# Experts: the down weights of an expert are loaded ahead of the next expert's up weights

## The edit

In the loop over experts on the SP queue, the load of expert e's down weights is moved between the loads of expert e+1's gate and up weights. The waits that belong to each load go with it.

```diff
             sp.wait_ge(hg_full, 16)
             load_gate_up(1)
             with sp.Fori(1, E - 1) as e:
-                load_gate_up(e + 1)
+                load_gate_up(e + 1, which=(0,))
                 load_down(e)
+                load_gate_up(e + 1, which=(1,))
             sp.wait_ge(g_lo, 2 * E)
             sp.dma_start(g_raw, a["w_down_rows"][E - 1]).then_inc(wg_full, 16)
```

## The computation

```python
def grouped_top2_moe(h, w_router, b_router, w_gate, w_up, w_down):
    probs = jax.nn.softmax((h @ w_router).astype(jnp.float32) + b_router, axis=-1)
    ...
    y = jnp.zeros_like(h)
    for e in range(N_EXPERTS):          # 16
        a = jax.nn.silu(h @ w_gate[e]) * (h @ w_up[e])      # 1024 x 512 each
        y = y + combine[..., e:e + 1] * (a @ w_down[e])     # 512 x 1024
    return y
```

## Where the time went without the edit

| | |
|---|---|
| time, median of 3 (lowest to highest) | 1112.24 us (1111.05 to 1112.33) |
| profiled execution: its own time, its span | 1112.31 us, 1110.2 us |
| mean granted TensorE clock | 0.98 |
| busy share of the span: PE, weight load, DVE, ACT, POOL | 96%, 82%, 64%, 44%, 11% |
| moved in each of slices 31 to 38 of 40 (832.7 to 1054.7 us) | 386 to 410 GB/s, DMA engines 90% busy or more |
| loads of gate, up, down weights: count, size, median from issue to landing | 16 each, 2048 KB, 11.4, 11.7, 11.7 us |

### Profiler output for the unedited kernel

How to read it: one execution, slowest core, us unless ns; L and a number is a source line. 1 busy time by engine, 2 the same in 40 slices (tenths; PEclk the granted TensorE clock), 3 DMA queues, 4 the chain that set the end, 5 groups by cost and what they waited for, 6 DMA issues and landing times.

```text
span 1110.2 us, 15629 instructions
## 1 busy us (share of the span) xinstructions
PE 1063.7 (96%) x5836; PEld 907.8 (82%) x5837; DVE 708.2 (64%) x1007; ACT 483.3 (44%) x607; POOL 121.7 (11%) x136
## 2 busy tenths in 40 slices
PE   5999999999999999899999999989999999999996
PEld 1589889999999999577889988867888888778773
DVE  4899895621122112577866557668478888888887
ACT  0631121123233222323542120264468888888864
POOL 3000000000000000000002110010224223233110
PEclk9999999999999999999999999869999999999999
DMA  8956433212222251304530062464779999999974
GB/s 331 359 186 220 171 118 122 79 39 96 76 77 76 75 153 41 121 20 103 180 152 1 1 249 97 165 224 157 284 263 386 387 409 386 409 389 410 390 221 189
DMA packets 40638, 216.73 MB, mean 195 GB/s; under 512 B 3689, under 2 KB 16725, under 8 KB 28425
## 3 DMA queue, kind: packets, MB, share of 16 engines
q1 hardware_dynamic: 34345, 194.81, 45.4%
q0 software_dynamic: 5664, 19.09, 6.7%
q10 hardware_dynamic: 580, 2.15, 0.6%
HBM read 194.98 MB, written 21.05 MB: 195 GB/s over the span
## 4 chain that ended last, share of the span: by engine, by line
PE 69%; DMA 14%; DVE 8%; ACT 4%; issue 3%; SPq 1%; DVEq 0%; ACTq 0%; POOLq 0%
PE bank L1080 18%; PE bank L1082 18%; PE bank L1081 18%; DMA z<-w_down_rows 9%; PE bank L1205 2%; DMA z<-w_up_rows 2%; DMA z<-x_cols 2%; PE bank L1219 2%; DVE d_hl L1999 2%; ACT d_hl L918 1%; PE bank L1071 1%; PE bank L1221 1%; PE bank L1140 1%; PE bank L1532 1%; DVE u_hl L1999 1%
## 5 line engine op out<-in xcount | busy, mean ns | idle before, releaser
L1080 PE MATMUL bank<-hT_hi,w_hl 128*128 128x320 f32 x704 | 218.5, 310 | 0.0
L1081 PE MATMUL bank<-hT_lo,w_hl 128*128 128x320 f32 x704 | 217.6, 309 | 0.0
L1082 PE MATMUL bank<-hT_hi,w_hl 128*128 128x320 f32 x704 | 217.5, 309 | 0.0
L1572 DVE TENSOR_TENSOR w_hl<-r,w_hl 128x1024 fp32r<-128x1024 f32 x52 | 63.2, 1222 | 138.6 <-ACT w_hl L745 138.6
L1080 PEld LDWEIGHTS bank<-hT_hi,w_hl 128*128 128x128 f32 x704 | 132.1, 188 | 6.1 <-issue 6.0
L1081 PEld LDWEIGHTS bank<-hT_lo,w_hl 128*128 128x128 f32 x704 | 132.1, 188 | 0.0
L1082 PEld LDWEIGHTS bank<-hT_hi,w_hl 128*128 128x128 f32 x704 | 132.1, 188 | 0.0
L745 ACT ACTIVATE w_hl<-r 128x1024 fp32r<-128x1024 f32 x52 | 54.2, 1053 | 92.9 <-PE bank L1082 92.9
L1999 DVE TENSOR_TENSOR g_hl<-z,g_hl 128x2048 fp32r<-128x2048 f32 x32 | 72.0, 2288 | 12.6 <-ACT g_hl L918 12.6
L1999 DVE TENSOR_TENSOR d_hl<-z,d_hl 128x2048 fp32r<-128x2048 f32 x30 | 67.4, 2289 | 19.6 <-ACT d_hl L918 19.5
L1999 DVE TENSOR_TENSOR u_hl<-z,u_hl 128x2048 fp32r<-128x2048 f32 x32 | 72.1, 2290 | 8.3 <-ACT u_hl L918 8.2
(11 more groups left out here) (377 smaller groups left out, 2292.4 us busy)
## 6 DMA issues: line engine op xcount, KB each, us to landing
z<-w_gate_rows SPq DMA_DIRECT2D x16, 2048.0 KB, 11.4
z<-w_up_rows SPq DMA_DIRECT2D x16, 2048.0 KB, 11.7
z<-w_down_rows SPq DMA_DIRECT2D x16, 2048.0 KB, 11.7
r<-w_in_blocks SPq DMA_DIRECT2D x26, 1024.0 KB, 4.8
z<-w_ada_blocks SPq DMA_DIRECT2D x8, 2048.0 KB, 8.3
r<-w_ada_blocks SPq DMA_DIRECT2D x4, 1024.0 KB, 8.2
r<-w_a SPq DMA_DIRECT2D x1, 4096.0 KB, 13.7
z<-w_out_halves SPq DMA_DIRECT2D x2, 2048.0 KB, 7.9
```

Of the source, the lines that this page charges most:

```text
L1080: MM(dst, sta(0), mov(0), start=start, stop=False)
L1081: MM(dst, sta(0), mov(1), start=False, stop=False)
L1082: return MM(dst, sta(1), mov(0), start=False, stop=stop)
L1572: V.tensor_tensor(w[:, f % 2, 1], raw[f // 2][:, :, (f % 2) * P:(f % 2 + 1) * P], w[:, f % 2, 0].bitcast(F32), ALU.subtract).then_inc(w_lo, 1)
```

## On the chip

| | before | after |
|---|---|---|
| time, median (lowest to highest) | 1112.13 us (1111.05 to 1112.33, 4 runs) | 1189.63 us (1185.36 to 1192.24, 4 runs) |
| profiled execution: its own time, its span | 1112.31, 1110.2 us | 1185.36, 1183.2 us |
| mean granted TensorE clock of the profiled execution | 0.98 | 0.96 |

A forecast was written before the change was run, and what follows sets the result against it. The prediction took a closed round of loads and splits as the bound: 11.5 + 11.4 = 22.9 us, 4.5 more than 18.39; eleven rounds add 49 us to 1112 us, giving 1161 us, range 1143 to 1178.

The forecast's parts named there:

- The mechanism: Expert loop, SP queue: down loads go out no earlier, up is held back 5.66 us to the same moment, behind 2 MB.
- The term for the splits: ScalarE and VectorE in the expert loop: from up's arrival to the end of the down splits, 11.4 us a round.
- The term that was mis-sized: Expert loop, down and up issued together until up arrives: two loads 10.5 us, about 11.5 with row gathers and row adds.
- ahead of the first down load and behind the last: Both ends of the expert loop: little added, as first experts have slack and the last up load leads into the same tail.
- The 1 us for row gathers: Expert loop transfers: row gathers and row adds beside the two loads raise 10.5 us to about 11.5 us.
- TensorE's gaps: TensorE in the expert loop: it idles before the up matmuls in the longer round; no size given.
- The strongest way to be wrong: Expert loop: transfers alone set the round, their order is neutral, time stays 1112 us; chance 0.07 for within 0.2%.

## Review

### Why the prediction was right in direction and too small

**The cause of the slowdown, 1112 to 1190 us.** The change puts the up load behind the down load. ScalarE and VectorE still split gate of e+1, then up of e+1, then down of e, so raw buffers are freed in that order; a down load cannot go out before the down splits have ended, and in the queue's program order an up load behind it cannot either. One closed round results: down and up issued together, up's arrival, up splits, down splits, the next pair. It takes 24.78 us where a round took 18.41 before, and the 6.37 us more, eleven times, are 70.1 us of the 73.0 us by which the profiled span grew. Two runs take it apart. With up held back to the same moment but sent ahead of down, the kernel took 1131.32 us with a round of 20.30 us: the late issue alone is worth 1.89 us a round, the 2 MB ahead of up the other 4.48. With only half of the down weights loaded in the loop, ahead of up, the round was 22.24 us and the time 1160.63 us.

**The mechanism was forecast.** The prediction said that down would not be loaded any earlier, that up would wait until the down splits end, and that ScalarE, which takes up first, would leave an early down load lying. In the trace the pair goes out 0.16 us after the down splits end, and the down splits follow the up splits without waiting for down.

**The term for the splits was right.** The prediction put 11.4 us from up's arrival to the end of the down splits; in the changed kernel's round from 941 us it is 11.28 us (954.82 to 966.10).

**The term that was mis-sized: from the end of the down splits to up's arrival.** The prediction took two loads at the loop's 400 GB/s, 10.5 us, with about 1 us for row gathers, 11.5 us in all. In the round from 941 us it took 13.9 us (0.16 to the first issue, 0.42 to the second, 13.3 to up's landing), and with the median landing of 12.8 us it is 13.4 us. The round came out at 24.78 instead of 22.9 us, and eleven times the missing 1.9 us are 21 us of the 24 us by which the profiled execution exceeded the forecast. Another 3.0 us lie ahead of the first down load and behind the last (-2.1 and +5.1), where the prediction added little.

What it left out is the start of a queue that has run empty. Its rate came from a loop whose queue always had another load in flight (395 GB/s from 840 to 1040 us). After the change the queue runs empty while the splits run (70 GB/s from 959.8 to 966.0), so each pair starts on an idle queue. There 2 MB took 7.7 us and, with half of the down weights loaded, 1 MB 5.1 us, which is 2.6 us per MB, close to the rate used, and roughly 2.5 us that do not shrink with the size. About 1 us of these is ahead of the data: in the round from 941 us no packet of the queue starts in the first 0.92 us after the issue. Where the rest lies is not shown. The Trainium skill, "DMA: Bandwidth & Descriptors", section "Anatomy of one DMA — SWDGE (gpsimd) path", gives about 2.0 us fixed plus the bytes at 436 GB/s for DMAs that GpSimd issues, another kind of queue. The two sizes here agree with that form, with a somewhat larger fixed part and a somewhat lower rate.

The 1 us for row gathers was about right. In the changed kernel's last pair, the only one that no gather follows, up landed after 12.0 us; with a gather 4.5 us behind the pair it was 12.5 to 13.0 us, with one 2.0 to 2.3 us behind 13.3 to 13.5 us. Without a gather it is still 12.6 us from the end of the splits to up's arrival, 2.1 more than the 10.5 us forecast for the two loads; that rests on one pair.

**The other explanation of that size fell.** The gate load goes out 6 us after the pair and might have shared the transfer rate. Held back until up had landed, it left up's landing (12.9 against 12.8 us) and the round (24.78 us) as they were, at 1187.27 us. The Trainium skill, same page, section "Queues, rings and completion order", says that each DMA engine takes one ring's descriptors in order. These landings agree with it.

**TensorE's gaps and clock are a consequence.** TensorE now stands idle 4.72 us ahead of the up matmuls (from the transposes at 953.86 to 959.18). Granted clock of the stretches around it:

```profile
954.50:959.10 4.60, 0.00 (x0) 0.94 0.87 374
959.10:961.80 2.70, 2.62 (x6) 0.50 0.00 0
961.80:966.50 4.70, 4.70 (x23) 0.98 0.68 108
```

(us, PE busy and count, granted clock, DMA share, GB/s.) The first six matmuls after the gap ran at a granted clock of 0.50, the lower level of 1.2 GHz, 0.43 us apart instead of 0.23. With 16 of a round's up matmuls left out the kernel took 1195.26 us and the round 25.26 us, no shorter than the 24.78 us of the change alone, so this sits in slack.

**The strongest way to be wrong did not come.** Had the transfers alone set the round, their order would have been neutral at 1112 us. They did not: the mean rate fell from 395 GB/s (840 to 1040 us, before) to 299 GB/s (865 to 1110 us, after), because loads waited for splits and splits for loads.

**What stays open.** The profiled execution was the fastest of four (1185.36 us); the others took 1189.33 to 1192.24 us. Where those 4 to 7 us lie is not shown, and the sum above explains the profiled one. An estimate from its rounds: had the eight whose row gather goes out 4.5 us behind the pair been as long as the three with 2.0 to 2.3 us (25.26 against 24.60 us), it would have taken some 5 us more.

### What to carry to other kernels

When several single-buffered loads share one in-order queue, issue them in the order in which their buffers come free and their consumers take them; a load moved ahead of another whose buffer is free earlier carries its own wait into that other load. To price such a move, follow one buffer round its whole cycle (issue, landing, consumers up to the release, next issue) rather than adding up busy shares. And when the move lets the queue run empty, price the first load after the gap by its own time from an idle queue (7.7 us here), not by the rate of a queue that never stops (at 400 GB/s 5.2 us for the same 2 MB).

### What the hardware showed that was not expected

A load on an idle queue cost some 2.5 to 3 us over its bytes at 400 GB/s, in each of the three kinds of load that were first on the queue in some run: down 7.7 us, gate 7.7 us, up 8.2 us for 2 MB. With two of the three passes of the up matmuls left out, the transfers came later, though TensorE had less to do: the row gather went out 0.67 us behind the down load instead of 2.0 to 4.5 us, and down and up landed after 8.3 and 13.4 us instead of 7.7 and 12.8. How much of the 0.6 us the gather makes is not shown, since no run moves it alone.
